# Two-block transformer kernel on one core: swiglu layers end with the last unit in halves, GpSimd makes the low halves of one weight chunk behind each addition

## The edit

In swiglu layers the last up chunk is multiplied in two halves of 128 hidden columns, each reported by itself (`glu_halved` for the first), and VectorE finishes the last unit half by half. TensorE's order at the end becomes: unit 9's rows for block 0, unit 10's rows for block 0 in two parts (each waits for its half), unit 9's rows for block 1, unit 10's rows for block 1. Behind an addition, at all five places, the low part of the second weight chunk is made by GpSimd in two halves of 1024 columns, at the head of what it does there; block 1's squares are shared as block 0's are; and block 0's low parts stand ahead of block 1's addition on VectorE. Counts of semaphores follow. The core of the diff:

```diff
 # counts: swiglu hid=N_GLU + 1, summed=N_GLU; halves_before counts the "swa" place too
 # @block.gpsimd, for each step, behind the loads of gains
+                if s == ("norm", "ahead") and net[net_at(at) - 1][0] == "add":
+                    m = at.chunk - 1 + AHEAD
+                    pool.wait_ge(lo_split, m)
+                    pool.wait_ge(hi_split, m + 1)
+                    for k, done in enumerate((front_half_lo, lo_split)):
+                        cols = slice(k * 1024, (k + 1) * 1024)
+                        nc.gpsimd.tensor_tensor(w_lo[:, m % RING, cols], raw[:, m % RAW, cols], w_hi[:, m % RING, cols].bitcast(f32),
+                                                ALU.subtract).then_inc(done, 1)
 # @block.scalar, add_ahead
                 norm_hi("at", then, C, [0])
-                x_guess(1, then)
+                shared_guess(1, then)
                 norm_hi("at", then, C, [1])
 # @block.vector
-            def add_ahead(factor, at, then, doubled):
+            def add_ahead(factor, at, then):
                 add(factor, at, [0])
                 shared_square(0, then)
                 shared_mean(0, then)
                 norm_scale("at", then, [0], 0, 2)
+                norm_lo("at", then, C, [0])
                 add(factor, at, [1])
-                norm_lo("at", then, C, [0])
-                if doubled:
-                    ...
-                lo_part(then.chunk - 1 + AHEAD, 0).then_inc(front_half_lo, 1)
+                shared_square(1, then)
+                shared_mean(1, then)
                 norm_scale("at", then, [1], 0, 2)
-                lo_part(then.chunk - 1 + AHEAD, 1).then_inc(lo_split, 1)
                 norm_lo("at", then, C, [1])
+                dve.wait_ge(lo_split, then.chunk + AHEAD)
+                def last_units():
+                    j, up = N_GLU - 1, total[1]
+                    for k in range(2):
+                        part = slice(k * S, (k + 1) * S)
+                        if k == 0:
+                            dve.wait_ge(glu_halved, at.up // (N_GLU - 1) + 1)
+                        else:
+                            dve.wait_ge(chunk_done, n + 3 * j + 1)
+                        V.reduce_sum(up[:, part], half_of_pair(1, k), X).then_inc(up_summed, 1)
+                        ...
+                        V.tensor_tensor(full[j % 2][:, part], up[:, part], relu[j % 2][:, part], ALU.mult)
+                        product = V.tensor_tensor(hid_h[:, j % 2, part], up[:, part], relu[j % 2][:, part], ALU.mult)
+                        ...
+                        V.tensor_tensor(hid_l[:, j % 2, part], full[j % 2][:, part], hid_h[:, j % 2, part].bitcast(f32),
+                                        ALU.subtract).then_inc(hid_lo, 1)
 # three(j), between lo(b + 1) and lo(b + 2)
-                    units(j + 1, t)
+                    if j == N_GLU - 2:
+                        last_units()
+                    else:
+                        units(j + 1, t)
 # @block.tensor, gate_up
+                    if j == N_GLU - 1:
+                        pair_chunk(n + 3 * j, hl, 1, some=[0]).then_inc(glu_halved, 1)
+                        pair_chunk(n + 3 * j, hl, 1, some=[1])
+                        return
 # down(): waits for hid_lo at.hid + j + 1 + end * max(parts)
                 down(N_GLU - 2, None, [0])
-                down(N_GLU - 2, None, [1], [0])
-                down(N_GLU - 1, None, [0])
-                down(N_GLU - 2, None, [1], [1])
+                down(N_GLU - 1, None, [0], [0])
+                down(N_GLU - 1, None, [0], [1])
+                down(N_GLU - 2, None, [1])
```

More of the change, by code:

```diff
@@ L229, in build @@
         cols_copied = sem("cols_copied")
-        up_halved = sem("up_halved")
+        up_halved, glu_halved = sem("up_halved"), sem("glu_halved")
         half_done, half_copied, cols_added = sem("half_done"), sem("half_copied"), sem("cols_added")
@@ L425, in counts @@
             if s[0] == "swiglu":
-                return dict(chunk=3 * N_GLU, y=1, copied=N_GLU, up=N_GLU - 1, hid=N_GLU, front=1, summed=N_GLU - 1)
+                return dict(chunk=3 * N_GLU, y=1, copied=N_GLU, up=N_GLU - 1, hid=N_GLU + 1, front=1, summed=N_GLU)
             if s[0] == "swa":
@@ L473, in halves_before @@
         def halves_before(at):
-            return sum(net[i] == ("norm", "ahead") and net[i - 1][0] == "add" and net[i + 1][0] != "swa"
-                       and before[i][1].chunk < at.chunk for i in range(len(net) - 1))
+            return sum(net[i] == ("norm", "ahead") and net[i - 1][0] == "add" and before[i][1].chunk < at.chunk
+                       for i in range(len(net) - 1))
         SEEN_BLOCKS = ((0, P), (P, SEEN))
@@ L674, in scale, with net_at @@
                 last.then_inc(probs_scaled, 2)
+            def net_at(at):
+                return [then for _, then in before].index(at)
             for s, at in before:
@@ L1613, in add_ahead @@
                 norm_scale("at", then, [0], 0, 2)
+                norm_lo("at", then, C, [0])
                 add(factor, at, [1])
-                norm_lo("at", then, C, [0])
-                if doubled:
-                    lo_part(then.chunk - 1 + AHEAD, 0)
-                    norm_scale("at", then, [1], 0, 2)
-                    norm_lo("at", then, C, [1])
-                    lo_part(then.chunk - 1 + AHEAD, 1).then_inc(lo_split, 1)
-                    return
-                lo_part(then.chunk - 1 + AHEAD, 0).then_inc(front_half_lo, 1)
+                shared_square(1, then)
+                shared_mean(1, then)
                 norm_scale("at", then, [1], 0, 2)
-                lo_part(then.chunk - 1 + AHEAD, 1).then_inc(lo_split, 1)
                 norm_lo("at", then, C, [1])
+                dve.wait_ge(lo_split, then.chunk + AHEAD)
             def add_last(factor, at, then):
@@ L1776, in units @@
                                     ALU.subtract).then_inc(hid_lo, 1)
+                def last_units():
[7 more added lines that the diff above has]
+                        V.reduce_sum(up[:, part], half_of_pair(1, k), X).then_inc(up_summed, 1)
+                        dve.wait_ge(cols_copied, at.copied + j + 1)
+                        if roots is not None:
+                            dve.wait_ge(silu_spread, j)
+                        dve.wait_ge(up_summed, at.summed + j + k)
+                        V.tensor_tensor(full[j % 2][:, part], up[:, part], relu[j % 2][:, part], ALU.mult)
+                        product = V.tensor_tensor(hid_h[:, j % 2, part], up[:, part], relu[j % 2][:, part], ALU.mult)
+                        if k == 0:
+                            again(product)
+                        else:
+                            product.then_inc(up_used, 1)
+                            dve.wait_ge(up_used, at.up + j)
+                        V.tensor_tensor(hid_l[:, j % 2, part], full[j % 2][:, part], hid_h[:, j % 2, part].bitcast(f32),
+                                        ALU.subtract).then_inc(hid_lo, 1)
                 by_token = spread[:, None, :].broadcast_to([P, 2, S])
@@ L2190, in _ @@
                     else:
-                        add_ahead(last[1], last_at, at, net[i + 1][0] == "swa")
+                        add_ahead(last[1], last_at, at)
                 elif s[0] in ("post", "add") and net[i + 1][0] == "norm":
@@ L2631, in gate_up @@
                         pe.wait_ge(up_summed, at.summed + j - 1 if t is None else t * 2 + (at.summed + j - 1))
+                    if j == N_GLU - 1:
+                        pair_chunk(n + 3 * j, hl, 1, some=[0]).then_inc(glu_halved, 1)
+                        pair_chunk(n + 3 * j, hl, 1, some=[1])
+                        return
                     pair_chunk(n + 3 * j, hl, 1, t)
                 def down(j, t=None, blocks=range(TB), parts=range(2)):
-                    pe.wait_ge(hid_lo, at.hid + j + 1 if t is None else t * 2 + (at.hid + j + 1))
                     end = j == N_GLU - 1
+                    pe.wait_ge(hid_lo, at.hid + j + 1 + end * max(parts) if t is None else t * 2 + (at.hid + j + 1))
                     row_chunk(n + 3 * N_GLU - 1 if end else n + 3 * j + 4, *hidden(j % 2), t is None and j == 0, end, t, blocks, parts)
```

## The program it belongs to

```python
for layer in range(2):
    h = h + 0.5 * swiglu(rms_norm(h, ffn1_norm[layer]), ffn1_w_in[layer], ffn1_w_out[layer])
    hn = rms_norm(h, mix_norm[layer])
    # layer 0: stick-breaking attention on hn; layer 1: sliding-window attention with sinks
    h = h + attention(hn) @ w_o
    h = h + 0.5 * swiglu(rms_norm(h, ffn2_norm[layer]), ffn2_w_in[layer], ffn2_w_out[layer])
    if layer == 0:
        k_shared, v_shared = rotary(k), v   # of rms_norm(h, kv_norm) @ kv_w
return rms_norm(h, final_norm)
# swiglu: gate, up = split(x @ w_in); (silu(gate) * up) @ w_out, hidden width 2816
# rms_norm: x * rsqrt(mean(x * x) + 1e-6) * gain
```

## The kernel as it stood

| | |
|---|---|
| time, median of 3 runs | 1762.26 us (1762.1 to 1762.57) |
| profiled execution | 1762.52 us, span 1760.7 us |
| PE | 1743.5 us (99%), 9629 matmuls |
| PEld | 1494.7 us (85%) |
| DVE | 1209.1 us (69%) |
| ACT | 859.8 us (49%) |
| POOL | 72.1 us (4%) |
| granted TensorE clock | 0.999 |
| chain that ended last | PE 41%, DVE 2%, ACT 1% of the span |

### Profiler output for the unedited kernel

The page is one execution under the profiler, slowest core; times in us unless marked ns, Lnnn a source line. Parts: engine busy times, 40 slices in busy tenths (PEclk is TensorE's granted clock), DMA queues, the critical chain, the costliest instruction groups (busy, mean ns, idle before and its releaser), DMA issues. The chain is left out here.

```text
span 1760.7 us, 24343 instructions
## 1 busy us (share of the span) xinstructions
PE 1743.5 (99%) x9629; PEld 1494.7 (85%) x9629; DVE 1209.1 (69%) x1280; ACT 859.8 (49%) x1063; POOL 72.1 (4%) x119
## 2 busy tenths in 40 slices
PE   9999999999999999999999999999999999999998
PEld 7988888888888888888888888888888888878887
DVE  7775575557566576667777766766676667877665
ACT  7545465556555464446343466533453434654343
POOL 1000000000120000000000000000010000410000
PEclk9999999999999999999999999999999999999999
DMA  9536355555646355555655553556556555355552
GB/s 309 196 101 211 121 190 192 191 191 187 198 161 214 123 186 193 191 191 180 207 175 191 196 168 131 169 192 203 178 179 226 186 191 191 109 168 191 200 181 96
DMA packets 216032, 319.17 MB, mean 181 GB/s; under 512 B 5841, under 2 KB 175969, under 8 KB 215954
## 3 DMA queue, kind: packets, MB, share of 16 engines
q1 hardware_dynamic: 210754, 301.23, 50.5%
q0 software_dynamic: 5056, 16.59, 3.0%
q10 hardware_dynamic: 144, 0.26, 0.0%
HBM read 315.70 MB, written 1.05 MB: 180 GB/s over the span
## 5 line engine op out<-in xcount | busy, mean ns | idle before, releaser
L1430 DVE TENSOR_TENSOR w_lo<-raw,w_hi 128x2048 fp32r<-128x2048 f32 x275 | 628.7, 2289 | 257.3 <-ACT w_hi L794 256.9
L794 ACT ACTIVATE w_hi<-raw 128x2048 fp32r<-128x2048 f32 x282 | 537.9, 1910 | 249.7 <-PE Y L2456 159.7
L2290 PE MATMUL C<-at_hl,w_hi 128*128 128x512 f32 x1424 | 339.0, 390 | 0.0
L2290 PEld LDWEIGHTS C<-at_hl,w_hi 128*128 128x128 f32 x1424 | 265.1, 188 | 53.6
L2456 PE MATMUL Y<-w_hi,hid_h 128*128 128x512 f32 x692 | 215.7, 393 | 0.7 <-DVE hid_l L1775 0.4
L2456 PE MATMUL Y<-w_lo,hid_h 128*128 128x512 f32 x692 | 213.9, 390 | 0.0
L2456 PE MATMUL Y<-w_hi,hid_l 128*128 128x512 f32 x692 | 213.4, 390 | 0.0
L2294 PEld LDWEIGHTS C<-at_hl,w_lo 128*128 128x128 f32 x1424 | 183.0, 191 | 7.2
L2294 PE MATMUL C<-at_hl,w_lo 128*128 128x256 f32 x1424 | 185.2, 283 | 0.0
L2456 PEld LDWEIGHTS Y<-w_lo,hid_h 128*128 128x128 f32 x692 | 129.9, 188 | 28.0
L2456 PEld LDWEIGHTS Y<-w_hi,hid_l 128*128 128x128 f32 x692 | 129.9, 188 | 27.8
(11 more groups left out here) (405 smaller groups left out, 2256.7 us busy)
## 6 DMA issues: line engine op xcount, KB each, us to landing
raw<-in_ffn_w_in SPq DMA_DIRECT2D x88, 1024.0 KB, 5.0
raw<-in_w_ff SPq DMA_DIRECT2D x64, 1024.0 KB, 5.4
raw<-in_ffn_w_out SPq DMA_DIRECT2D x44, 1024.0 KB, 5.0
raw<-in_w_mem_kv SPq DMA_DIRECT2D x16, 1024.0 KB, 5.4
raw<-in_w_qkv SPq DMA_DIRECT2D x12, 1024.0 KB, 5.2
raw<-in_sb_w_qkv SPq DMA_DIRECT2D x12, 1024.0 KB, 5.1
raw<-in_w_in_ab SPq DMA_DIRECT2D x8, 1024.0 KB, 10.7
raw<-in_w_mem_q SPq DMA_DIRECT2D x8, 1024.0 KB, 4.9
```

What stands on the lines that cost most here:

```text
L794: nc.scalar.activation(w_hi[:, n % RING, :], raw[:, n % RAW, :], ACT.Copy).then_inc(hi_split, 1)
L1430: V.tensor_tensor(w_lo[:, n % RING, :], raw[:, n % RAW, :], w_hi[:, n % RING, :].bitcast(f32), ALU.subtract).then_inc(lo_split, 1)
L2290: mm(tiles(C[:, 2 * pair + i, :], 2), wh[:, k, i * P:(i + 1) * P], hl[:, k, :, :], start=k == 0, stop=False)
```

## Forecast, written ahead of the run

TensorE, busy through nearly the whole span, was taken as the bound. Place losses 1.9 + 0.45 + 2.55 + 2.55 + 0.45 + 0.45 = 8.35 us on the median 1762.26 gave 1770.6 us; 8-in-10 range 1764 to 1774.5.

## Measured

Change in run time: +0.44%.

The changed kernel takes 1770.43 us (median of 6 runs, 1769.06 to 1771.07); before, 1762.41 on the same chip (6 runs, 1762.1 to 1762.67). The ratio is 1.0044, 95% interval 1.0034 to 1.0055: slower, by 8.0 us, where 1770.6 was predicted. The profiled execution took 1770.37 with a span of 1768.5, 7.8 more than before, at the same granted clock (0.999, TensorE's upper level in both).

What follows compares the result with a forecast made beforehand.

Steps and rivals of the forecast that it cites:

- The end in halves: Swiglu end: a half takes 2.03 us, the second follows 1.93 later; a 0.45 us wait replaces another, nothing won.
- first place: Swiglu to stick attention (983 to 1002 us): next matmul predicted 1.9 us late.
- third place: Swiglu to the kv columns (1284 to 1304 us): next matmul predicted 2.55 us late.
- sixth place: End of the last layer: last rows wait for the second half, 0.45 us predicted.
- The new order: Behind the addition: block 1's addition queues behind block 0's low parts, ending 2.05 us later in the third place.
- GpSimd's halves: Low parts behind the additions: each 128x1024 subtraction takes 2.35 us on GpSimd, a pair 4.7.
- The port: Behind the additions: GpSimd's halves hold VectorE operations with two SBUF inputs; third place's square waits until 1302.16.
- the first rival: The port doesn't hold the square: 3.45 us lost in all, 1765.7 us; chance 0.22.
- fourth place: Swiglu to sliding-window attention (1485 to 1503 us): next matmul predicted 2.55 us late.
- Second and fifth: Attention to swiglu (1105 to 1119 and 1562 to 1576 us): 0.45 us late each.
- the second rival: Faster: block 1's scaled rows stay hidden behind TensorE's block 0 work, waits go: 3.6 us, 1758.7; chance 0.07.
- The loads moved on GpSimd's queue: Tables, gains and doubled keys behind GpSimd's halves: costed at nothing; a late gain would hold VectorE 2 us at most.

Runs made afterwards that it cites:

- four pieces: The kernel after with GpSimd's low parts as four subtractions of 512 columns per place instead of two of 1024; 1771.05 us, ratio 1.0051.
- short pieces: The kernel after with GpSimd's two subtractions cut to 512 columns each, half of the low parts left out; 1764.91 us, ratio 1.0014.
- the addition in front: The kernel after with block 1's addition again ahead of block 0's low parts on VectorE; 1770.15 us, ratio 1.0042.

## Looking back

### Why the prediction was right

**The end in halves: right.** A half was to take 2.03 us and the second 1.93 more: 984.00 to 986.03 in the first place, and 1.95. The reduce still starts behind the 2.29 us low part. TensorE's wait for the second half was taken as 0.45, from start to start; by the same measure it is 0.39 in the third place (1291.16 to 1292.01 at a pitch of 0.46; the 0.23 in the row is the idle time alone). In the first place TensorE also waits 0.46 for the first half, a wait I had at nothing. The halves alone give no gain; the sixth place loses 0.63 for 0.45.

**The new order: the delay right, its weight wrong.** In the third place the addition was to end 2.05 late and it is 2.00 (1301.43 against 1297.64, less the 1.79 by which the place begins later). But the prediction's "This decides" does not stand. Undone by itself, with the hold in place, the order gives back 0.3 us, no more than the spread of the runs; the hold, undone by itself, 5.5. The order's own 4.9 lies under the hold, because both delay the same chain and the later of the two sets it.

**GpSimd's halves: right.** 2.35 each, 4.7 a pair: measured 4.72 to 4.77 a pair. The rows that the estimate came from were half as long, so it was a guess beyond them that came out well; two pieces of 512 columns now take 2.52, and a pair of 1024 1.88 times that.

**The port: right, and the step that carried the result.** Squares, and the small steps that read two operands from SBUF, are held to the end of GpSimd's instruction; additions and low parts, with an operand in PSUM, run at 1.22 and 0.68 beside it. The Trainium skill (SBUF, State Buffer, "Who interferes with whom") says that issue order decides who blocks, and for a whole instruction. The four pieces agree, in both directions: 1.03 us for the square, and then 5.37 for the pieces. Block 1's scaling, which the prediction let be held too, begins behind the pair in every run, so no run shows a scaling held. Without the hold the first rival was to lose 1.05, 1.4, 1.75 and 0.45 and gain twice 0.6, 3.45 in all; the short pieces lose 0.86, 1.28, 1.71 and 0.59 and gain 0.97 and 1.07, 2.4.

**The third place: mis-sized, 1.85 for 2.55.** I moved the row of before along, and in it 3.59 us lie from the addition of block 0 to its scaling; now it is 3.20 (1294.08 to 1297.28). With an addition 0.16 earlier than taken, GpSimd starts 0.55 sooner, and the path from the pair's end to the scaling is 1.80 for 1.95. These are the 0.70. In the first, third and fourth place what lets GpSimd start is not the scaling that I had there: in all five places the pair begins 0.16 behind ScalarE's rounding of the chunk, and in the fourth (1499.81) 0.15 before block 0's scaling ends. ScalarE's rounding and the scaling follow the same root, so the time hardly changes. The fourth loses 2.26 for 2.55 and the first 1.38 for 1.9 (1.61 from its own reduce, which comes 0.23 earlier than before); there the turns wait 0.84, less than the 1 us that was named as a sign.

**Second and fifth: right**, 0.44 and 0.46 (1569.42 is 6.71 late, the matmul behind the turns 7.17).

**The waits that there were to win: misread.** For the second rival the prediction added up 1.4 us of waits for the turns. The view gives their sum and longest, but not where they are: 1.04 of the 1.4 is the wait at 7.6 us, ahead of all six places (nor do all of the largest waits belong to these places). That rival had some 2.6 us to win and not 3.6. The forecast itself doesn't use this sum.

**What was not foreseen: 0.8 us in the sliding-window stage**, between the fourth and fifth place. Queue of SP, before and then after:

```profile
1530.26 2.41 SPq L623 DMA_DIRECT2D xn<-arena  x4
```

```profile
1536.04 3.51 SPq L623 DMA_DIRECT2D xn<-arena  x4
```

Four small transfers are issued, 0.6 us each; after, the last takes 1.1 longer to issue. VectorE and TensorE, after:

```profile
1540.97 0.69 DVE L2081 TENSOR_TENSOR arena<-xn,arena 128x512 f32<-128x512 f32 x1 [0.87 <-DMA xn<-arena]
...
1542.31 0.42 DVE L1878 TENSOR_TENSOR hid_l<-Y,hid_h 128x256 fp32r<-128x256 f32 x1
...
1542.83 0.70 PE L2490 MATMUL Y<-w_hi,hid_h 128*128 128x512 f32 x2 [0.98 <-issue]
```

VectorE waits 0.87 for the transfer, its low part comes late, and TensorE starts as that low part ends: the wait that the profile puts down to "issue" is one for VectorE. It comes in the three kernels that reach this stage 5.8 to 6.3 us late (after, the addition in front, four pieces: 3.51, 3.63 and 3.28 for the four), not in those that are up to 4.9 late. What holds SP's issue stays open, and so does whether it is held in every execution: the six of after go from 1769.06 to 1771.07, and one was profiled. So the total agrees partly by luck: the prediction had 1.5 too much in the first, third and fourth place, and this 0.8, with 0.2 more than predicted at the end, made up for most of it. Without them 8.35 would stand against 6.8, and not against 7.8.

**The loads moved on GpSimd's queue: right at nothing.** In the third place the gain is issued at 1303.36 and the scaling with it begins at 1308.61 without a wait.

### What to carry to other kernels

Work given to an idle GpSimd is free only while VectorE has no operation with both inputs in SBUF due; lay it beside operations that read PSUM, and look for the small steps too, since one column is held to the end of the instruction as well. Where two delays lie on one chain, add each by itself to the kernel before and take each by itself out of the kernel after: added alone, the order cost 4.9 us and GpSimd's halves nothing; taken out alone, the order gave back 0.3 and the hold 5.5. Either pair of runs by itself would have named one cause and missed the other. And ask of a gain taken place by place where it is positive: two of the five places were worth keeping.

### What the runs showed that was not expected

- A 128x1 step with two SBUF inputs took 1.73 us instead of 0.22 beside GpSimd's subtraction.
- VectorE gets in between two GpSimd instructions queued back to back, and then GpSimd waits: 5.37 for 5.03 us in four pieces.
- Two pieces of 512 columns take 2.52 us, two of 1024 4.74, four of 512 5.03: some 0.15 us for each instruction more.
- In one execution TensorE's granted clock fell to 0.50 for some 2 us behind a wait of 1.75 us, and 24 matmuls took 1.3 us longer; waits of 1.80 and 2.09 at the same place of two other kernels did not bring it down.
- The issue of one small transfer by SP took 1.1 us longer in the kernels that came to it 5.8 us or more late.
